# Score products of two heads in one block, upper and lower 64 rows in turn

### Which function is being tuned?

```python
xn = rms_norm(x, norm_pre_g)
h, b_gate, c_gate, z_conv, q, k, v, z_attn, q_idx, k_idx, w_idx = split(xn @ w_in)
y_conv = b_gate * conv3_causal(c_gate * h) * silu(z_conv)
q, k, q_idx, k_idx = rope on the first quarter of the dims of each
# per block of 128 queries
score = sum_h w_idx[h] * relu(q_idx[h] @ k_idx.T)      # admissible keys only
sel   = top_k(score, 256)
att   = q[head] @ k[head].T * 64 ** -0.5               # 8 heads of 64
p     = softmax(att on sel)
y_attn = (p @ v) * silu(z_attn)
out = x + rms_norm(concat(y_conv, y_attn) @ w_out, norm_post_g)
```

### Which lines change?

A step `Sa` now makes the scores of heads 2a and 2a+1. For each half of the keys the three products of the two heads alternate: one on rows 0 to 63, one on rows 64 to 127, into different banks. One signal (+2) follows the whole pair. The first pair waits for both conv blocks to leave their banks, and a later pair for both masks of the pair before. TensorE's list has four `S` steps in place of eight, and some other steps change places around them (`T4` comes after `W5.2`, for example). The lists of the other engines stay.

```diff
-PE_STEPS = steps("""W1.0 W1.1 W1.2 W1.3 W2.0 W2.1 W2.2 W2.3 S0 W3.0 S1 W3.1 S2 T0 W3.2 W3.3 S3 T1 O0 W4.0 S4 W4.1 O1 W4.2 T2 W4.3 S5
-T3 W5.0 W5.1 T4 O2 W5.2 O3 W5.3 S6 T5 Y S7 O4 T6 F0 O5 F1 T7 F2 O6 F3 O7 F4 F5 F6 F7""")
+PE_STEPS = steps("""W1.0 W1.1 W1.2 W1.3 W2.0 W2.1 W2.2 W2.3 S0 W3.0 W3.1 T0 S1 W3.2 W3.3 T1 O0 W4.0 W4.1 O1 W4.2 T2 W4.3 S2
+T3 W5.0 W5.1 O2 W5.2 T4 O3 W5.3 S3 T5 Y O4 T6 F0 O5 F1 T7 F2 O6 F3 O7 F4 F5 F6 F7""")
...
-                    if a < 2:
-                        pe.wait_ge(S["c_summed"] if a else S["h_summed"], 1)
-                    pe.wait_ge(S["k_lo"], a // 2 + 1)
-                    if a >= 2:
-                        pe.wait_ge(S["s_masked"], a - 1)
+                        pe.wait_ge(S["c_summed"], 1)
+                    pe.wait_ge(S["k_lo"], a + 1)
+                    if a >= 1:
+                        pe.wait_ge(S["s_masked"], 2 * a)
                     for n in range(2):
                         cols = slice(n * HALF, (n + 1) * HALF)
-                        i = three(pb[b0 + n], QTh[r:r + HD, blk, :], QTl[r:r + HD, blk, :], KH[r:r + HD, blk, cols], KL[r:r + HD, blk, cols], True, True)
-                    i.then_inc(S["s_psum"], 1)
+                        for q, k, first, last in ((QTh, KH, True, False), (QTh, KL, False, False), (QTl, KH, False, True)):
+                            for half in range(2):
+                                r = HD * half
+                                i = mm(pb[5 * half + n], q[r:r + HD, a, :], k[r:r + HD, a, cols], start=first, stop=last)
+                    i.then_inc(S["s_psum"], 2)
```

More of the change, by code:

```diff
@@ L650, in _ @@
                 if kind == "S":
-                    b0 = 5 * (a % 2)
-                    blk, r = a // 2, HD * (a % 2)
                     if a == 0:
                         pe.wait_ge(S["qT_lo"], 1)
-                    if a < 2:
-                        pe.wait_ge(S["c_summed"] if a else S["h_summed"], 1)
-                    pe.wait_ge(S["k_lo"], a // 2 + 1)
-                    if a >= 2:
-                        pe.wait_ge(S["s_masked"], a - 1)
+                        pe.wait_ge(S["c_summed"], 1)
+                    pe.wait_ge(S["k_lo"], a + 1)
+                    if a >= 1:
+                        pe.wait_ge(S["s_masked"], 2 * a)
                     for n in range(2):
                         cols = slice(n * HALF, (n + 1) * HALF)
-                        i = three(pb[b0 + n], QTh[r:r + HD, blk, :], QTl[r:r + HD, blk, :], KH[r:r + HD, blk, cols], KL[r:r + HD, blk, cols], True, True)
-                    i.then_inc(S["s_psum"], 1)
+                        for q, k, first, last in ((QTh, KH, True, False), (QTh, KL, False, False), (QTl, KH, False, True)):
[3 more added lines that the diff above has]
+                    i.then_inc(S["s_psum"], 2)
                 if kind == "T":
```

### What does the profiler show before the change?

The page is one execution under the profiler, slowest core; times in us unless marked ns, Lnnn a source line. Parts: engine busy times, 40 slices in busy tenths (PEclk is TensorE's granted clock), DMA queues, the critical chain, the costliest instruction groups (busy, mean ns, idle before and its releaser), DMA issues.

```text
span 251.7 us, 2827 instructions; the slowest of 8 cores (243.1 to 251.7 us)
## 1 busy us (share of the span) xinstructions
PE 211.6 (84%) x958; PEld 168.9 (67%) x958; DVE 200.5 (80%) x338; ACT 138.3 (55%) x215; POOL 160.2 (64%) x78
## 2 busy tenths in 40 slices
PE   6389994999899999999999744786998665989991
PEld 5168882878645888888888644785676545867880
DVE  1149999938867988997888899999669997989624
ACT  3199894432556175563778863543863544667422
POOL 6023459307032999999983589999998570794310
PEclk9999999599995999999999997599999795899998
DMA  5999980025800012200224511564463240572202
GB/s 117 263 367 307 328 305 31 0 85 156 308 9 0 20 63 86 40 3 1 86 83 167 184 66 53 204 214 139 156 202 125 83 167 0 165 225 113 83 0 83
DMA packets 10850, 32.01 MB, mean 127 GB/s; under 512 B 1730, under 2 KB 3010, under 8 KB 10836
## 3 DMA queue, kind: packets, MB, share of 16 engines
q1 hardware_dynamic: 10692, 31.58, 38.8%
q10 hardware_dynamic: 144, 0.26, 0.3%
HBM read 30.72 MB, written 0.52 MB: 124 GB/s over the span
## 4 chain that ended last, share of the span: by engine, by line
DVE 40%; PE 25%; ACT 19%; issue 8%; DMA 6%; SPq 1%; DVEq 1%; ACTq 0%
ACT junk L832 9%; PE banks L469 5%; DMA xraw<-xT 4%; PE banks L471 4%; PE banks L470 4%; DVE sqsum L949 3%; DVE KL L993 3%; DVE cv L1131 2%; DVE ge L1082 2%; DVE cand L1084 2%; PE banks L674 2%; PE banks L687 2%; DVE ga L1164 2%; DMA ks<-kk 2%; ACT xh L749 2%
## 5 line engine op out<-in xcount | busy, mean ns | idle before, releaser
L419 POOL TENSOR_TENSOR wlo<-wraw,whi 128x1024 fp32r<-128x1024 f32 x30 | 85.0, 2849 | 49.7 <-ACT whi L719 49.7
L832 ACT ACTIVATE junk<-key,cand 128x512 bf16<-128x512 int16 (+1 forms) x32 | 23.1, 720 | 23.5 <-DVE cand L1084 14.4
L719 ACT ACTIVATE whi<-wraw 128x1024 fp32r<-128x1024 f32 x32 | 32.9, 1050 | 5.0 <-DMA wraw<-units 5.0
L469 PE MATMUL banks<-xh,whi 128*128 128x512 f32 x64 | 27.5, 430 | 3.8 <-DVE wlo L939 3.8
L470 PE MATMUL banks<-xl,whi 128*128 128x512 f32 x64 | 26.7, 418 | 0.0
L471 PE MATMUL banks<-xh,wlo 128*128 128x512 f32 x64 | 26.4, 412 | 0.0
L469 PE MATMUL banks<-whi,xh 128*128 128x512 f32 x64 | 25.0, 391 | 0.0
L471 PE MATMUL banks<-whi,xl 128*128 128x512 f32 x64 | 24.9, 389 | 0.0
L470 PE MATMUL banks<-wlo,xh 128*128 128x512 f32 x64 | 24.9, 389 | 0.0
L1078 DVE TENSOR_SCALAR_CACHE_REDUCE junk<-key,cand 128x512 bf16<-128x512 int16 (+1 forms) x32 | 23.8, 745 | 1.1 <-DVEq L1069 0.2
L548 PE MATMUL banks<-xo,whi 128*128 128x260 f32 x48 | 15.7, 349 | 7.8 <-DVE wlo L905 5.0
(11 more groups left out here) (224 smaller groups left out, 570.4 us busy)
## 6 DMA issues: line engine op xcount, KB each, us to landing
wraw<-units SPq DMA_DIRECT2D x33, 512.0 KB, 4.3
xraw<-xT SPq DMA_DIRECT2D x7, 512.0 KB, 13.6
more_raw<-units SPq DMA_DIRECT2D x7, 512.0 KB, 3.3
iqraw<-w_iq SPq DMA_DIRECT2D x2, 520.0 KB, 14.9
adm<-admit SPq DMA_DIRECT2D x2, 512.0 KB, 4.3
xo_raw<-own_T SPq DMA_DIRECT2D x1, 520.0 KB, 18.0
x_first<-xT SPq DMA_DIRECT2D x2, 256.0 KB, 4.2
xrow<-own_rows SPq DMA_DIRECT2D x1, 512.0 KB, 11.8
```

The lines of the kernel that those rows point to most:

```text
L419: g.tensor_tensor(unit_lo(n), unit_raw(n), unit_hi(n).bitcast(F32), ALU.subtract).then_inc(S["w_lo_pool"], 1)
L469: mm(acc, lh, rh, start=first, stop=False)
L719: A(unit_hi(n), unit_raw(n), ACT.Copy).then_inc(S["w_hi"], 1)
L832: A(junk[:, HALF:SEQ], src, ACT.Sign, scale=-1.0, bias=cand[:], accum_out=below[:]).then_inc(S["below_ready"], 1)
```

### How fast was the old version?

| what | us |
|---|---|
| time, median of 3 runs | 251.25 (250.22 to 251.97) |
| profiled execution, its own time | 253.49 |
| its span on the slowest core | 251.7 |
| TensorE busy | 211.6 (84%) |
| VectorE busy | 200.5 (80%) |
| GpSimd busy | 160.2 (64%) |
| ScalarE busy | 138.3 (55%) |

### What was expected?

The chain of waits was taken to run through TensorE until the attention gate's projection, then VectorE for some twenty microseconds, then TensorE; little of the 6.3 us saved lay on it, leaving about nothing: 250.5 us, range 247.8 to 253.8.

### What happened to the run time?

The edit cost 0.84% of the run time.

The changed kernel took 253.04 us (median of 5 runs, 252.63 to 253.27) against 251.09 us for the kernel before beside it (5 runs, 249.63 to 251.97): a ratio of 1.0084, 95% interval 1.0044 to 1.0124. The change makes the kernel about 2 us slower. The ratios in this document leave out executions in which part of the chip ran slowed, so they are not the quotients of the medians beside them.

The account below looks back on a forecast made before the run.

Parts of the forecast that it names:

- slight lean to a gain: Whole kernel: what remains is about nothing, leaning to a gain where a wait gets shorter; faster by over 1% 0.25.
- half a microsecond: Head 4's transposes now stand behind a projection step, which may cost half a microsecond.
- the saving: Score blocks: a pair of heads takes about 1.6 us instead of 3.2; TensorE loses 6.3 us over four pairs.
- the first pair's later start: Ahead of the gate's projection: 1.6 us waiting plus two 1.6 us pairs replace 4.8 us; gate product moves tenths at most.
- VectorE sets the pace: From the gate product at 187.06 on: saved TensorE time lengthens waits for VectorE, already 3.04 us at 197.46.
- the zero that the sum had: Whole kernel: savings become waits and small costs remain, so about nothing is left; within 1% 0.54.
- the two halves might not overlap: Score blocks: early pairs take 6.4 us, gate product 3.2 us late, time 254.4 us; overlap was given three in four.

### Why was the prediction wrong?

It forecast 250.5 us, no change with a slight lean to a gain; the kernel took 253.04 us, 0.84% slower, which is inside the stated range and on the other side of zero.

**The main cause.** Of the new order, one step makes the slowest core, and so the time, longer: the transposes of head 4 stand behind a step of the conv gate's projection instead of ahead of head 2's product with V. With that step alone put back, and everything else of the change kept, the kernel took 251.56 us, a ratio to the kernel before of 1.0004 (0.9967 to 1.0042) in place of 1.0084. In a second pair of kernels, with head 0's product with V one step later in both, the same step moved the time from 252.49 to 250.58 us (ratios to the kernel before 1.0072 and 0.9995). ScalarE copies the transposes late, VectorE's low part of head 4 waits for the copy (1.36 us on core 1 where it waited for nothing), and the conv gate, the masks of heads 6 and 7 and the end follow behind it.

**The step that failed.** The prediction saw this move and put it at "half a microsecond". Put back, it gave 2.0 us by the ratios in the first pair of kernels (1.5 by the medians) and 1.9 in the second; each figure is good to about 1.4 us, an estimate from the intervals of the ratios. Half of that is in the rows: the stretch from head 2's sum to head 4's low part is 0.52 us before, 1.9 to 2.1 with the step late and 0.7 to 1.0 with it back, and in the profiles the time from the gate product to the end differs by 0.9 us in both pairs of kernels. The rest is not settled. In the second pair, which was timed side by side, it isn't the slowest core's alone: averaged over cores and executions the span fell by 2.4 us (247.6 to 245.3). One candidate is TensorE's clock near the end: the late step belongs to longer waits of TensorE there (ahead of the conv gate's transposes 2.5 us on core 1 with the step late, 1.5 with it back), and in the five profiles with it late the stretch from head 6's mask to the end is 27 to 29 us, instead of 25.5 to 26.4, on 9 of 40 cores, against none of 24 in the three profiles without it. But in two of the five it happens on no core, the changed kernel once more and the one with the two heads' products not alternating, and these are as slow (1.0081 and 1.0088).

**What was right: the saving, and where it goes.** A pair of heads takes 1.59 us as forecast, at the full clock, so over four pairs TensorE lost 6.4 us of work (the forecast has 6.3). Ahead of the gate's projection the first pair's later start eats what the pairs save: the gate product on core 1 is at 182.64 before and 182.48 after. Behind it VectorE sets the pace, and the saved time becomes waiting: on core 1 TensorE waits 13.8 us for the other engines where it waited 8.7. With the costly step put back the change is level (1.0004), which is the zero that the sum had. That is in part luck, since the cost of the next paragraph, which the sum lacked, hardly reaches the slowest core. In the profile of the kernel before, two cores, one of them the slowest, already took 64.6 and 65.0 us from the gate product to the end, and the other six about 62.4; with the step put back all eight take 64.5 to 65.5.

**What was left out.** The prediction held VectorE's own work for fixed. It isn't: since head 0's product with V came earlier in the new order, ScalarE rounded a weight unit earlier, GpSimd's subtractions closed up, and the second scaling by 1/sum, 0.25 us of work, took 2.14 us on core 1. Cutting those subtractions to 64 columns brought the stretch from the gate product to head 3's mask from 6.9 to 2.5 us (medians; 4.3 before the change, where two of the eight cores, the slowest among them, already had 7.4), so the cause of the slow scalings is shown. About 0.5 to 0.95 us of it comes back in the conv products behind, which then meet less of GpSimd. In the time it can't be seen: with that product moved later the kernel took 252.49 us (1.0072); the stretch shrank on five cores and stayed at 7.0 to 7.6 us on three, two of them the slowest. On the median core it can: with both steps moved its span is 245.1 us, against 247.0 with head 4's transposes alone put back and 246.2 before the change.

**Rivals that fell.** That the two halves might not overlap (254.4 us): they do. That the low clock of the first executions (0.85 to 0.88) made the loss: the changed kernel once more, with 0.89 to 0.92 on six of eight cores, has the ratio 1.0081.

### What carries over to other kernels?

Where an engine is busy 84% of the span but its waits end at another engine, time taken off it comes back as waits; ask first which engine's result ends each wait behind the change. When blocks of a hand-ordered list are moved, price each step that moves behind another by the whole chain that it feeds (here transposes, a copy, a low part, a gate, two masks), and test the moves one by one: one pair of swapped steps decided the sign here. And judge by the slowest core: an edit that helps five cores of eight needn't show in the time, and one that costs six cores of eight needn't either.

### What did the runs show of the hardware?

- Products of two heads on the upper and lower 64 rows overlap almost fully: twelve in 1.59 us at the full clock, as long as six alone. Alternating them isn't needed: with three of one head queued ahead of three of the other a pair took 1.60 us too. The Trainium skill's "TensorEngine Tiling (Array Packing)", section Key Properties, says that tiles work independently and in parallel; the trace agrees (1.59 us).
- A VectorE operation of 0.25 us with its operands in SBUF ended only when GpSimd's subtraction beside it ended (188.33 and 188.27 us on core 1), and took 0.25 us when the subtraction was short. Operations that read PSUM beside it, such as the low parts of 1.21 to 1.23 us, kept their time. The Trainium skill's "SBUF — State Buffer", section Who interferes with whom, says that GpSimd and certain VectorE operations hold a port pair for a whole instruction and the other blocks; these numbers agree.
- After two waits of TensorE of 2.11 and 1.83 us with 1.7 us of work between them, core 0 of the changed kernel ran the next stretch at a granted clock of 0.50, that is 1.2 GHz, and the eight transposes took 1.97 us. The length of the waits alone doesn't decide it: on core 1 they were longer, 2.46 and 1.93 us with 1.6 us of work between them, the granted clock stayed at 1.00, and the transposes took 1.09 us. Core 0, then core 1:

```profile
221.82 0.66 PE L697 MATMUL banks<-ident,gz 128*128 128x128 f32 x4 [2.11 <-DVE gz L1147]
222.23 1.30 PE L687 MATMUL banks<-PT,VP 128*128 128x256 f32 x8
225.35 1.97 PE L674 MATMUL banks<-ident,Pr 128*128 128x128 f32 x8 [1.83 <-ACT Pr L872]
```

```profile
222.17 0.66 PE L697 MATMUL banks<-ident,gz 128*128 128x128 f32 x4 [2.46 <-DVE gz L1147]
...
225.70 1.09 PE L674 MATMUL banks<-ident,Pr 128*128 128x128 f32 x8 [1.93 <-ACT Pr L872]
```

The windows of core 0 (stretch, length, TensorE busy and count, granted clock, DMA share, GB/s):

```profile
220.00:224.00 4.00, 1.71 (x12) 0.90 0.88 157
224.00:226.00 2.00, 0.65 (x3) 0.50 0.65 246
226.00:230.00 4.00, 4.00 (x15) 0.50 0.00 0
```
